# Prompt heads of a streaming encoder on eight cores: a written order per engine, head 0 scored within the last value tiles, stick-breaking values as interleaved column halves

**Trace summary.** How to read it: one execution, slowest core, us unless ns; L and a number is a source line. 1 busy time by engine, 2 the same in 40 slices (tenths; PEclk the granted TensorE clock), 3 DMA queues, 4 the chain that set the end, 5 groups by cost and what they waited for, 6 DMA issues and landing times. The chain is left out here.

```text
span 494.4 us, 7504 instructions; the slowest of 8 cores (482.9 to 494.4 us)
## 1 busy us (share of the span) xinstructions
PE 446.2 (90%) x3071; PEld 384.4 (78%) x3071; DVE 249.2 (50%) x421; ACT 191.8 (39%) x305; POOL 69.9 (14%) x74
## 2 busy tenths in 40 slices
PE   5897999999699999999998557868999999998994
PEld 5896999998588877678883246546898999997993
DVE  2798232433034300030002535886276999999982
ACT  4871001111012200251110536434384877766761
POOL 0457110000001000000000000000002454453000
PEclk9978999899899999999999678998988888898997
DMA  6944434456754236320003926431396899894001
GB/s 162 328 173 124 175 132 143 155 170 213 256 188 134 84 130 253 129 86 1 0 1 46 360 109 240 156 116 43 101 294 202 229 317 311 287 288 148 1 1 46
DMA packets 26658, 78.27 MB, mean 158 GB/s; under 512 B 2816, under 2 KB 5632, under 8 KB 26496
## 3 DMA queue, kind: packets, MB, share of 16 engines
q1 hardware_dynamic: 26176, 76.22, 47.1%
q0 software_dynamic: 448, 1.57, 1.0%
HBM read 75.66 MB, written 2.13 MB: 157 GB/s over the span
## 5 line engine op out<-in xcount | busy, mean ns | idle before, releaser
L586 PE MATMUL ps<-xg_hi,w_hi 128*128 128x364 f32 (+1 forms) x192 | 69.1, 360 | 9.3 <-DVE w_lo L422 3.4
L587 PE MATMUL ps<-xg_lo,w_hi 128*128 128x364 f32 (+1 forms) x192 | 66.3, 345 | 0.0
L1573 PE MATMUL ps<-hg,ff_hi 128*128 128x272 f32 x352 | 58.9, 313 | 1.2 <-DVE hg L1351 1.2
L744 PE MATMUL ps<-w_hi,xg_hi 128*128 128x512 f32 (+1 forms) x144 | 57.5, 399 | 0.0
L746 PE MATMUL ps<-w_hi,xg_lo 128*128 128x512 f32 (+1 forms) x144 | 56.2, 390 | 0.0
L745 PE MATMUL ps<-w_lo,xg_hi 128*128 128x512 f32 (+1 forms) x144 | 56.2, 390 | 0.0
L1573 PEld LDWEIGHTS ps<-hg,ff_hi 128*128 128x128 f32 x352 | 50.0, 205 | 1.5 <-DVE hg L1351 1.4
L586 PEld LDWEIGHTS ps<-xg_hi,w_hi 128*128 128x128 f32 x192 | 39.1, 204 | 14.5 <-issue 5.7
L417 DVE TENSOR_TENSOR w_lo<-ring_a,w_hi 128x1024 fp32r<-128x1024 f32 (+1 forms) x16 | 21.3, 1338 | 52.9 <-ACT w_hi L298 52.7
L589 PE MATMUL ps<-xg_hi,w_lo 128*128 128x364 f32 (+1 forms) x192 | 44.7, 344 | 0.0
L587 PEld LDWEIGHTS ps<-xg_lo,w_hi 128*128 128x128 f32 x192 | 39.2, 204 | 0.0
(11 more groups left out here) (169 smaller groups left out, 720.8 us busy)
## 6 DMA issues: line engine op xcount, KB each, us to landing
v<-in_w_gu SPq DMA_DIRECT2D x19, 512.0 KB, 6.0
v<-in_k_cache SPq DMA_DIRECT2D x16, 512.0 KB, 5.1
v<-in_v_cache SPq DMA_DIRECT2D x16, 512.0 KB, 5.2
kT<-in_w_gu SPq DMA_DIRECT2D x16, 512.0 KB, 5.0
ring_a<-in_w_kv SPq DMA_DIRECT2D x14, 512.0 KB, 5.1
v<-in_w_q SPq DMA_DIRECT2D x8, 512.0 KB, 5.6
ring_a<-in_w_gu SPq DMA_DIRECT2D x8, 512.0 KB, 5.9
v<-in_x_t SPq DMA_DIRECT2D x7, 544.0 KB, 12.6
```

What stands on the lines that cost most here:

```text
L586: nc.tensor.matmul(out, w[0], xg_hi[:, k, a:a + n], start=(k == 0), stop=False)
L587: nc.tensor.matmul(out, w[0], xg_lo[:, k, a:a + n], start=False, stop=False)
L744: nc.tensor.matmul(out, x[0], w[0], start=(k == 0), stop=False)
L1573: nc.tensor.matmul(ps[:, bank, 0:2 * TOK], w[:, e], x[:, e], start=(begins and e == 0), stop=False)
```

**Old kernel.**

| what | value |
|---|---|
| three executions | 522.96 us median, 491.96 to 523.63 |
| profiled execution | 496.23 us |
| its span, slowest core | 494.4 us (cores 482.9 to 494.4) |
| PE busy | 446.2 us, 90% |
| DVE busy | 249.2 us, 50% |
| ACT busy | 191.8 us, 39% |
| mean granted clock of the two dies | 0.946 and 0.924 |

**Computes.**

```python
# n = RMSNorm(x); qkv = n @ w_in; 4 differential heads, 8 stick-breaking heads
def _diff_attention(q, k, v, ...):            # two 64-wide maps per head, 128-wide values
    s = einsum(q, k) * 64 ** -0.5
    p = softmax(where(visible, s - slope * dist, NEG_INF))
    a = p[:, :, 0] - lam * p[:, :, 1]         # lam: one number from four 64-vectors
    o = a @ v
    return o * rsqrt(mean(o * o) + eps) * subln_g * (1.0 - lam_init)

def _stick_breaking(q, k, v, ...):            # 64-wide heads
    z = einsum(q, k) * 64 ** -0.5
    log_keep = where(causal, log_sigmoid(-z), 0.0)
    after = cumsum(log_keep, reverse=True) - log_keep
    a = where(causal, exp(log_sigmoid(z) + after), 0.0)
    return a @ v

h = x + concat(diff, stick) @ w_out
y = RMSNorm(h + SwiGLU(RMSNorm(h)))
```

**Patch.**

- TensorE, VectorE and ScalarE each get an explicitly written sequence of head steps in place of the loops. Scores of heads 1 to 4 are placed before or between the transposes and values of earlier heads; the values of a differential head are issued as a whole, after the scores of a later head.
- Head 0 is scored before the last value tile (64 rows). Its bias, minimum and exponentials run in that tile too, into two places of `ring_a` and with no slot of `z`.
- The values of two stick-breaking heads are issued together, block by block: the two heads write opposite halves of the output partitions, in different banks.
- The lambda, gain and selection tables are loaded in the projection stage, into the space of the old `rstd` tile, and the lambda arithmetic moves to VectorE's value stage.
- The scores of the cached rows and their loads are spread otherwise over the key and value tiles. W_out uses the seven places of `ring_c` and one more; the first feed-forward units use the two places of head 0, once it is transposed.
- The sample's results are joined, normalised and transposed later in the stage (head 8 and after), where before it was from head 3 on.

```diff
+            sp.dma_start(t["lam_in"], t["lambdas"].rearrange("a n -> (a n)").partition_broadcast(P)) \
+                .then_inc(t["tables_loaded"], 16)
+            sp.dma_start(t["sub"], t["subln"].partition_broadcast(P)).then_inc(t["tables_loaded"], 16)
+            sp.dma_start(t["picked"], t["pick"]).then_inc(t["tables_loaded"], 16)
+            load_far(28, NG - 1)
+            sp.wait_ge(w_lo_done, 13)
+            sp.dma_start(ring_a[:, 0], t["near"]).then_inc(t["near_loaded"], 16)
+            sp.wait_ge(w_lo_done, 14)
+            sp.dma_start(ring_a[:, 1], t["stick"]).then_inc(t["stick_loaded"], 16)
...
             keep_far(8)
             weigh_far()
+            def weigh_first_head():
+
+                for m in range(2):
+                    act.wait_ge(t["lows_done"], m + 1)
+                    x = ring_a[:, 2 + m]
+                    nc.scalar.activation(x, x, ACT.Exp, bias=t["bias"][:, 0, m:m + 1], scale=-SLOPES[0],
+                                         accum_out=t["row_sum"][:, 0, m:m + 1]).then_inc(t["weights"], 1)
+
             for n in range(NV):
                 if n == 2:
+                    act.wait_ge(t["lam_dve"], 2)
+                    nc.scalar.activation(t["lam"][:, 2:4], t["lam"][:, 0:2], ACT.Exp).then_inc(t["lam_act"], 1)
                     for G in range(len(FAR_GROUPS)):
                         collect_far(G)
+                if n == NV - 1:
+                    weigh_first_head()
                 if n == NT - 1:
                     for i in range(KD + 4, NW - 1):
                         high_w(i)

             query(7)
...
             for i in range(KD + 4, NW):
                 low_w(i)
+            rows, second, first = 2 * HEADS_D * OWN_S, NT + 1, NT + 2
+            dve.wait_ge(t["lam_act"], 1)
...
+            dve.wait_ge(t["near_loaded"], 16)
+            for m in range(2):
+                dve.wait_ge(t["scored"], m + 1)
+                x = ps[:, 2 * m:2 * m + 2].rearrange("p b n -> p (b n)")
+                nc.vector.tensor_tensor_reduce(ring_a[:, 2 + m], x, ring_a[:, 0], 1.0, 3e38, ALU.add, ALU.min,
+                                               t["lowest"][:, 0, m:m + 1]).then_inc(t["biased"], 1)
+                dve.wait_ge(t["biased"], m + 1)
+                nc.vector.tensor_scalar(t["bias"][:, 0, m:m + 1], t["lowest"][:, 0, m:m + 1], SLOPES[0], None,
+                                        ALU.mult).then_inc(t["lows_done"], 1)
...
-                    if u == 5 and k >= 3 and k % 2 == 1:
-                        score_far((k - 3) // 2)
-                    if u == 6 and k % 2 == 0:
-                        score_far(3 + k // 2)
-                    if u == 7 and k == 0:
-                        score_far(7)
+                    if u == 5 and k in (3, 6):
+                        score_far(k // 3 - 1)
+                    if u == 6 and k in (1, 4, 7):
+                        score_far(2 + k // 3)
+                    if u == 7 and k in (1, 3, 5):
+                        score_far(5 + k // 2)
                 if u == 2:
                     token_sums()
                 if u == 3:
                     spread_rstd(0)
                     spread_rstd(1)
+            def score_first_head():
+
+                pe.wait_ge(v_read, NV - 2)
+                for b in range(2):
+                    for m in range(2):
+                        rows = slice(m * CHUNK, (m + 1) * CHUNK)
+                        last = nc.tensor.matmul(ps[:, 2 * m + b], q_all[rows, 0], kT[rows, 0, b * BANK:(b + 1) * BANK],
+                                                start=True, stop=True)
+                        if b:
+                            last.then_inc(t["scored"], 1)
+
             for half in range(HALVES):
                 for tile in range(NT):
                     n = half * NT + tile
+                    if n == NV - 1:
+                        score_first_head()
                     rows = P if tile < NT - 1 else DEC
                     if n < 6:
                         pe.wait_ge(k_read, NC * (KD - 1) if n < 3 else NC * KD)

                             turn_far(4 + k // 4)
                         if n == 7 and k % 4 == 2:
...
-    Z, AT, LAG = 8, 4, 2
-    FIRST, JOIN = -2, 3
-
-    scored_at = {i: [i + 2] for i in range(FIRST, FIRST + HEADS_D)}
-    for head in range(HEADS_D, NH, 2):
-        scored_at[head - 2] = [head, head + 1]
-    items = []
-    for i in sorted(scored_at):
-        for head in scored_at[i]:
-            items += [(head, m) for m in range(2 if HEADS[head][0] == "d" else 1)]
+    Z, AT = 8, 4
+
+    SCORED = list(range(HEADS_D)) + list(range(HEADS_D, NH, 2))
+    items = [(head, m) for head in SCORED for m in range(2 if head < HEADS_D else 1)]
+    for head in SCORED[HEADS_D:]:
+        items.insert(items.index((head, 0)) + 1, (head + 1, 0))
...
+    slots = {item: n % Z for n, item in enumerate(items[2:])}
+    slot_user = {item: items[2:][n - Z][0] if n >= Z else None for n, item in enumerate(items[2:])}
...
-        cycle = [V_LAST] + early_k + [A_NEAR, late_k[0]] + list(range(V_DIFF, V_STICK)) + late_k[1:]
-        cycle += [A_STICK] + list(range(V_STICK, C_FIRST)) + [A_OUT, A_OUT + 1]
-        place_of = [A_OUT, A_OUT + 1] + list(range(C_FIRST, C_FIRST + AHEAD))
-        place_of += [cycle[(i - len(place_of)) % len(cycle)] for i in range(len(place_of), NU)]
-        AHEAD_FF = len([i for i in range(U_FF, NU) if place_of[i] >= C_FIRST])
+        cycle = [A_FIRST, A_FIRST + 1] + early_k + [A_NEAR, late_k[0]] + list(range(V_DIFF, V_STICK)) + late_k[1:]
+        cycle += [A_STICK] + list(range(V_STICK, C_FIRST)) + [V_LAST]
+        place_of = list(range(C_FIRST, C_FIRST + AHEAD)) + [V_LAST]
+        assert len(place_of) == U_FF
+        place_of += [cycle[(i - U_FF) % len(cycle)] for i in range(U_FF, NU)]
...
+        def scores_kept(head, m, n=SEQ):
+
+            return ring_a[:, A_FIRST + m] if head == 0 else z[:, slots[head, m], 0:n]
...
                 elif place_of[i] < K_FIRST:
-                    sp.wait_ge(t["w_lo_done"], 2 * KD - 3 + place_of[i])
+                    sp.wait_ge(a_turned, 2)
...
+            def collect_head(head):
+                collect(2 * head)
+                collect(2 * head + 1)
+
             act.wait_ge(t["v_done"], NV)
-            act.wait_ge(zeroed, 2)
-            act.wait_ge(lam_dve, 2)
-            nc.scalar.activation(lam[:, 2:4], lam[:, 0:2], ACT.Exp).then_inc(lam_act, 1)
-            for i in range(FIRST, NH + 1):
-                if i == NH - 1:
+            collect_sample()
+            collect_head(0)
+            exps(1)
+            exps(2)
+            result(0)
+            collect_head(1)
+            exps(3)
+            keep(4)
+            keep(5)
+            result(1)
+            collect_head(2)
+            result(2)
+            collect_head(3)
+            keep(6)
+            keep(7)
+            result(3)
+            for head in range(HEADS_D, NH, 2):
+                if head == NH - 2:
                     prompt_d_out()
-                if i == NH:
                     sample_d_out()
-                for G, (head, _) in enumerate(groups):
-                    if head == i:
-                        collect(G)
-                if i >= 1:
-                    result(i - 1)
-                for head in scored_at.get(i, ()):
-                    first_stage(head)
-                if i == FIRST:
-                    collect_sample()
-                if i == JOIN:
+                collect_head(head)
+                if head + 5 < NH:
+                    keep(head + 4)
+                    keep(head + 5)
+                if head == NH - 4:
                     sample_s_out()
+                collect_head(head + 1)
+                result(head)
+                result(head + 1)
...
+            second_stage(0)
             dve.wait_ge(t["v_done"], NV)
             nc.vector.memset(z[:, :, SEQ:SEQ + 1], 1.0).then_inc(zeroed, 1)
-            nc.vector.memset(lam_row[:], 1.0).then_inc(zeroed, 1)
...
-            for i in range(0, NH):
-                for head in scored_at.get(i, ()):
-                    if HEADS[head][0] == "d":
-                        for m in range(2):
-                            biased_scores(head, m)
-                for head in scored_at.get(i - 1, ()):
-                    if HEADS[head][0] == "s" and head == HEADS_D:
-                        dve.wait_ge(stick_loaded, 16)
-                    second_stage(head)
-                if i == 1:
-                    dve.wait_ge(picked_loaded, 16)
+            for head in (1, 2):
+                for m in range(2):
+                    biased_scores(head, m)
+                if head == 1:
                     dve.wait_ge(far_collected, 1)
                     nc.vector.tensor_tensor(o_far[:], o_far[:], picked[:], ALU.mult).then_inc(far_picked, 1)
-                if i == JOIN:
+            second_stage(1)
+            for m in range(2):
+                biased_scores(3, m)
+            second_stage(2)
```

(186 more changed lines are left out.)

88 lines of the change are left out of this document (25 added, 63 removed).

**Forecast.** TensorE, with most work but not always fed between values and W_out, was taken as the bound: 11 us of waits, 2 of clock and 2 of values save 15, 2 return in the feed-forward; 492 becomes 479 us, range 470 to 488.

**After the run.** Run time went down by 5.8%.

The changed kernel took 463.62 us in the median of four executions (462.77 to 466.17). In some executions the cores of one or both dies show a granted clock of 0.85 to 0.91 and take longer, so the ratio is taken from the others, where the kernel before took 491.96 and 492.72 us. It is 0.9425 with a 95% interval of 0.936 to 0.9491.

The account below looks back on a forecast made before the run.

Parts of the forecast that it names:

- The waits: Differential heads' transposes standing behind VectorE's combination of two maps, 14.1 us in all; the new order was to gain 11 us.
- the clock: TensorE's granted clock of 0.77 and 0.74 in the two gap windows; 18.7 us of busy time to shrink by about 2 us.
- Head 0 ahead of time: Scores of the first differential head, about 2.4 us, only move ahead of the stage's start; neither gain nor cost.
- The column halves: Stick-breaking values, 17.9 us on TensorE, may overlap a little better when issued as alternating halves; 2 us gained.
- the stick-breaking half: Heads 4 to 11 before W_out: 2 us gained on the values, with waits on VectorE from 320 us on remaining.
- VectorE's scans: From 320 us on TensorE's waits for them remain, as VectorE is busy for 15.63 of 20 us there.
- Loads and cached-row scores: Moved, along with the lambda arithmetic, under engines with slack; put at no gain.
- given back in the feed-forward: Feed-forward stage starts earlier with as many places free but less time to fill them; 2 us lost.

**Why the direction was right and the size was not.**

- **The result against the forecast.** 479 us and 470 to 488 us were forecast from 492 us, and faster by over 2% as the likeliest outcome. It came to 463.6 us, ratio 0.9425. The direction held; the gain was twice the size, 28 instead of 13 us. In the medians of the cores 24.2 us of it came between the last full value tile and W_out, where 15 us were forecast, 2.7 us ahead of that and 1.2 us behind it.
- **The main cause.** It is the order of TensorE's instructions in the four differential heads. With only that order put back to the old one the stage from the last full value tile to W_out grew from 68.8 to 83.7 us, 14.9 of the 24.2 us that the change took off it. With only the scores of three steps moved ahead in the kernel before, it fell from 93.0 to 81.1 us, 11.9 us.
- **Why the order weighs so much.** VectorE adds the bias to the scores of head h+1 before it combines head h. In the old order TensorE issued those scores only after the transposes of head h-1 and the values of head h-2. So scores, two biases of 1.22 us and a combination of 1.28 us stood one behind the other for each head. TensorE waited 4.5 to 5.1 us in each such round, and the transposes of heads 0, 1 and 2 started 9.9 and 11.8 us apart. In the new order those of heads 0 to 3 start 8.9, 6.6 and 3.5 us apart. The forecast had the new work fill the waits; the runs showed that the early scores also take them away.
- **The waits, forecast at 11 us, were worth about 12.** The forecast read 14.1 us of waits ahead of three heads' transposes. From the last full tile to the transposes of head 4 TensorE stood idle for 16.4 us before and for 4.2 us after. This term came near.
- **The step that failed first: the clock, put at 2 us, was worth about 7.5.** The forecast took the mean granted clock of whole windows, 0.77 and 0.74, and let 18.7 us of busy time shrink by 2 us. But a mean counts the waits too, and the work behind a wait ran at half the speed: eight transposes took 1.97 us and not 1.09, the scores of one head 3.2 to 3.8 us and not 1.99. In the same stretch TensorE was busy for 35.1 us before and 29.5 us after, although it does about 2 us more work there after; 7.5 us is that difference for equal work, an estimate from these numbers. Idle transposes alone, put into the gaps of the kernel before with its order kept, brought the clock of the stretch to 1.00 on three cores and the kernel's own work there to 27.1 us, and the stage fell by 4.2 us in the median with 88 more transposes in it. The clock and the order are not two separate gains: with the old order put back TensorE was idle 9.8 us longer and busy 4.6 us longer with the same instructions. The Trainium skill, "TensorE: Matmul & The Clock Gate", the section "The HAM clock gate", says that the clock has two levels, 1.2 and 2.4 GHz, and that idle time lowers it. The trace agrees: eight transposes took 1.97 us behind the 4.5 us waits and 1.09 us elsewhere, and the 36 us behind the first transposes were at 1.00 in the changed kernel.
- **Head 0 ahead of time is worth 4.5 us and not nothing.** The forecast said that its scores only move. They do, 2.0 us each way, but behind them the scores of head 1 had to wait for VectorE's bias of head 0. With head 0 scored after the values that wait was 2.85 us, the scores behind it took 2.9 to 3.8 us instead of 1.99 on seven of eight cores, and the stage was 73.3 us. These 4.5 us are part of the waits and the clock above and not a further term.
- **The column halves, forecast at 2 us, are worth 1.5.** Of the 8.3 us less that TensorE was busy with stick-breaking values, the alternation itself brought 1.4 us; the rest came from issuing 32 in one stretch. With the values head after head the stage was 70.3 us.
- **The second step that failed: the stick-breaking half, for which the forecast had only the 2 us of the values.** From the transposes of head 4 to W_out it took 35.1 instead of 41.5 us, and about 2 us of these 6.4 are work that only moved to the other side of the mark. TensorE was busy for 25.2 instead of 35.1 us and idle for 9.9 instead of 6.4. The column halves explain 1.5 us. The rest must lie in whole-head transposes and values and in the scores between two transposes; these were not tried one by one. The forecast expected VectorE's scans to hold TensorE up there. The longest wait, 6.1 us for a scan, is in part the new order's own: VectorE takes the sample's join and normalisation first, and stands 2.4 us without work for the join before the scan. No run moved the join.
- **Loads and cached-row scores, put at nothing, gave 3 us.** The last full value tile ended at 252.3 instead of 255.0 us. Before, TensorE waited 1.4 to 3.9 us at a time for a cached-key load in the key projection, and in the changed kernel 0 to 1.4 us. That the new spacing is the reason is read from the two traces; no run isolates it.
- **The early tables were not tried alone.** Where other waits were gone, a late table did show. With the gaps filled four cores stood 3.2 to 5.3 us for it and started head 0's transposes 2 to 4 us later than the others. With the early scores alone two cores stood 5.8 and 5.9 us for it. In the changed kernel that wait cannot occur, and how much it would cost there stays open.
- **Nothing was given back in the feed-forward.** 2 us were set aside; from W_out to the end it took 137.6 instead of 138.8 us.

**What to carry to other kernels.**

When an engine waits for another again and again, follow one round through all engines in their written order and ask which instruction of the waiting engine feeds the one that it waits for. A producer's call moved one step ahead can open the round. With the wait goes the slower clock behind it, so price the clock by single instructions right behind a wait, set beside the same instructions elsewhere (1.97 and 1.09 us here), and not by the mean of a window. Ask of a saving in busy time what makes it: of the 8.3 us of values here the alternating halves, which looked like the reason, made 1.4.

**What the runs showed of the hardware.**

- 32 matmul records of stick-breaking values, one pair of heads, in four groups of 8 between transposes took 4 x 1.09 us, in one stretch 2.54 us, and alternating between column halves 1.97 us, all at clock 1.00. The stretch mattered more than the halves.
- Transposes of the identity, 26 in 3.06 us put into waits of about 4.5 us, kept the granted clock at 1.00 over two windows in which the same core had 0.71 and 0.79 without them.
- Behind a wait of 2.85 us eight matmul records of scores took 2.9 to 3.8 us on seven cores and 1.99 us on the eighth, in one execution.
- A 64 KB table, loaded at the stage's start along with the 512 KB weight units and issued ahead of them, took 4.8 us from issue to landing on one core and 9.4 and 9.7 us on two others of the same execution. VectorE waited from 0 to 5.3 us for it.
